# The input linear ahead of a first attention, in full precision or in three rounded passes

### Which function is being tuned?

```python
h = rmsnorm(x, norm_g[i]) * (1 + scale) + shift
hc = rmsnorm(ctx, norm_g[i]) * (1 + cscale) + cshift
a_val, a_gate, q, k, v, b_gate = jnp.split(h @ w_in, EVEN_SPLITS, axis=-1)
q = apply_rope(rmsnorm(to_heads(q, N_Q_HEADS), q_norm_g[li]), cos, sin)
k = apply_rope(rmsnorm(to_heads(k, N_KV_HEADS), k_norm_g[li]), cos, sin)
ck, cv = jnp.split(hc @ w_in[:, EVEN_SPLITS[2]:EVEN_SPLITS[4]], 2, axis=-1)
ck = rmsnorm(to_heads(ck, N_KV_HEADS), k_norm_g[li])
k_all = jnp.concatenate([ck, k], axis=1)
v_all = jnp.concatenate([cv, to_heads(v, N_KV_HEADS)], axis=1)
y = even_mix(a_val, a_gate, q, b_gate, k_all, v_all, pool_w[li], pool_scale[li], ev_w_out[li])
x = x + gate * y
```

### What does the change do?

The token linear splits the normalised x and each weight tile into a rounded part (ACT) and the rest (DVE for x, GpSimd for the weights), and adds three products: high by high, high by low, low by high. The low part of x is written over x, and that of the weights over the ring's tile, so x is read from memory again at the start of attention. The four context tiles, still in full precision, come first, in banks of their own; the first is ahead of the turn of the gate rows. The two value tiles are worked together, 256 columns wide, with the tokens as the stationary side.

```diff
-        ("ev_in", 24, 24),
+        ("ev_in", 24, 20),
...
-    XT_ = sb("resid", KB * T)
-    WR = sb("w_ring", RING * TILE)
+    with ExitStack() as f32_use:
+        XT_ = f32_use.enter_context(nc.sbuf_tensor("resid", [P, KB * T], F32))
+        WR = f32_use.enter_context(nc.sbuf_tensor("w_ring", [P, RING * TILE], F32))
+
+    XLOW = ctx.enter_context(nc.sbuf_tensor("resid_low", [P, KB, T], F32R))
+    WLOW = ctx.enter_context(nc.sbuf_tensor("w_ring_low", [P, RING, KB, P], F32R))
...
+        def part_high(a_, k):
+            wait(a_, "scaled", k + 1)
+            nc.scalar.activation(dst[:, k, :], src[:, k, :], ACT.Identity, bias=shift(k)).then_inc(n_sem["shifted"], 1)
+
+        def part_scale(k):
+            nc.vector.scalar_tensor_tensor(src[:, k, :], src[:, k, :], gain(k), rinv[:, :], ALU.mult,
+                                           ALU.mult).then_inc(n_sem["scaled"], 1)
+
+        def part_low(v_, k):
+            wait(v_, "shifted", k + 1)
+            nc.vector.scalar_tensor_tensor(XLOW[:, k, :], src[:, k, :], shift(k),
+                                           dst[:, k, :].bitcast(F32), ALU.add, ALU.subtract).then_inc(h_lo, 1)
...
-    EV = ([("val", 0), ("val", 1), ("gate", 0), ("gate", 1), ("k", 0), ("k", 1), ("kctx", 0), ("kctx", 1),
-           ("v", 0), ("v", 1), ("vctx", 0), ("vctx", 1)] + [("q", i) for i in range(6)]
-          + [("bgate", i) for i in range(6)])
+    EV = ([("vctx", 0), ("vctx", 1), ("kctx", 0), ("kctx", 1), ("val", 0), ("val", 1), ("gate", 0), ("gate", 1),
+           ("k", 0), ("k", 1), ("v", 0), ("v", 1)] + [("q", i) for i in range(6)] + [("bgate", i) for i in range(6)])
+    N_CTX = 4
+    hw_hi, hw_lo = sem("ev_w_hi"), sem("ev_w_lo")
+    ctx_out, v_half, x_back = sem("ctx_out"), sem("v_half"), sem("x_back")
+    PTB_, PTA_ = (t[:, :, :, :].rearrange("p a k t -> p (a k t)") for t in (PTB, PTA))
+    WHI = [t[:, at_:at_ + 2 * TILE].rearrange("p (i k n) -> p i k n", i=2, k=KB)
+           for t, at_ in ((PTB_, KB * T + A_Q), (PTA_, A_S0 + 2 * T + 4 * H - 12800))]
+    HPARTS = [PTB[:, 0], XLOW]
...
-        after = h0_done + [(mod_done, 3)]
-        done = pairs_done(PLAN["ev_in"], 24) + [(e_head, N_ROT), (pool_mix, 2), (e_qn, len(SEGS))]
+        after = ctx_done + [(h_lo, KB), (mod_done, 3)]
+        done = pairs_done(PLAN["ev_in"], 20) + [(e_head, N_ROT), (pool_mix, 2), (e_qn, len(SEGS))]
+
+        def weight_high(a, j):
+
+            a.wait_ge(w_full[slot(EvIn.st, j)], 16 * loads(EvIn.st, j))
+            nc.scalar.activation(WHI[j >= 12][:, j % 2], W[:, slot(EvIn.st, j)], ACT.Identity).then_inc(hw_hi, 1)
+
+        def weight_low(g, j):
+
+            g.wait_ge(hw_hi, j - N_CTX + 1)
+            nc.gpsimd.tensor_tensor(WLOW[:, slot(EvIn.st, j)], W[:, slot(EvIn.st, j)],
+                                    WHI[j >= 12][:, j % 2].bitcast(F32), ALU.subtract).then_inc(hw_lo, 1)
+
+        def sums(j, seg, w):
+
+            kind, i = EV[j]
+            return PS[:, 6 + i, 0:w] if kind == "kctx" else PS[:, 2 * pair(EvIn.st, j - N_CTX) + seg, 0:w]
+
+        def context(p, j):
+
+            kind, i = EV[j]
+            st = EvIn.st
+            wait_tile(p, st, j)
+            for k in range(KB):
+                if kind == "kctx":
+                    mm = nc.tensor.matmul(PS[:, 6 + i, 0:CTX], W[:, slot(st, j), k, :], CTN[:, k, :],
+                                          start=(k == 0), stop=(k == KB - 1))
+            for tb in range(CTX // P if kind == "vctx" else 0):
+                for k in range(KB):
+                    mm = nc.tensor.matmul(PS[:, 2 + i, tb * P:(tb + 1) * P], CTN[:, k, tb * P:(tb + 1) * P],
+                                          W[:, slot(st, j), k, :], start=(k == 0), stop=(k == KB - 1))
+            mm.then_inc(w_done[slot(st, j)], 1)
+
+        def linear(p, j, between):
+
+            st = EvIn.st
+            p.wait_ge(hw_lo, j - N_CTX + 1)
+            if j == N_CTX + 1:
+                p.wait_ge(ctx_out, 2)
+            wait_pair(p, st, j - N_CTX)
+            w = [WHI[j >= 12][:, j % 2], WLOW[:, slot(st, j)]]
+            for k in range(KB):
+                if j == N_CTX:
+                    p.wait_ge(h_lo, k + 1)
+                for h in range(2):
+                    for q, (a, b) in enumerate(((0, 0), (0, 1), (1, 0))):
+                        mm = nc.tensor.matmul(PS[:, 2 * pair(st, j - N_CTX) + h, :], w[a][:, k, :],
+                                              HPARTS[b][:, k, h * H:(h + 1) * H],
+                                              start=(k + q == 0), stop=(k == 7 and q == 2))
+                if k == 1:
+                    between(j)
+            mm.then_inc(w_done[slot(st, j)], 1)
+
+        def values(p, j, between):
+
+            st = EvIn.st
+            s = slot(st, j)
+            p.wait_ge(hw_lo, j + 1 - N_CTX + 1)
+            for x in range(2):
+                wait_pair(p, st, j - N_CTX + x)
+            w = [WHI[0], WLOW[:, s:s + 2]]
+            for tb in range(8):
+                out_ = PS[:, 2 * pair(st, j - N_CTX + tb // 4) + tb % 4 // 2, tb % 2 * 256:tb % 2 * 256 + 256]
+                for k in range(KB):
+                    for q, (a, b) in enumerate(((0, 0), (0, 1), (1, 0))):
+                        h = HPARTS[b][:, k, tb * P:(tb + 1) * P]
+                        if (tb, k, q) == (7, 7, 2):
+                            for x in range(2):
+                                nc.tensor.matmul(out_[:, x * P:(x + 1) * P], h, w[a][:, x, k, :], start=False,
+                                                 stop=True, skip_group_check=True).then_inc(w_done[s + x], 1)
+                        else:
+                            mm = nc.tensor.matmul(out_.rearrange("p (x n) -> p x n", x=2), h, w[a][:, :, k, :],
+                                                  start=(k + q == 0), stop=(k == 7 and q == 2),
+                                                  skip_group_check=True)
+                if tb == 0:
+                    between(j + 1)
+                if tb == 3:
+                    mm.then_inc(v_half, 1)
 
         def pe(p):
-            st = EvIn.st
-            wait_done(p, EvIn.after)
-            p.wait_ge(tab_in, 96)
+            wait_done(p, ctx_done)
 
             def heads(j):
 
 
+                if segs_of(j - 1) and segs_of(j - 1)[0][0] == 0:
+                    p.wait_ge(mod_done, 3)
                 for g, _, h, w, _r in segs_of(j - 1):
                     p.wait_ge(e_sq, g + 1)
                     if g >= 2:
@@ -627,46 +725,81 @@
                                          AR[:, QN + (r % 2) * H:QN + (r % 2) * H + w],
                                          start=True, stop=True).then_inc(e_rot, 1)
 
-            for j, (kind, i) in enumerate(EV):
-                src = CTN if kind in ("kctx", "vctx") else HT
-                width = CTX if kind in ("kctx", "vctx") else T
-                if kind in ("v", "vctx"):
-
-                    wait_tile(p, st, j)
-                    wait_pair(p, st, j)
-                    s, b = slot(st, j), 2 * pair(st, j)
-                    for tb in range(width // P):
-                        for k in range(KB):
-                            mm = nc.tensor.matmul(PS[:, b + tb // 4, (tb % 4) * P:(tb % 4 + 1) * P],
-                                                  src[:, k, tb * P:(tb + 1) * P], W[:, s, k, :],
-                                                  start=(k == 0), stop=(k == KB - 1))
-                        if tb == 0:
-                            heads(j)
-                    mm.then_inc(w_done[s], 1)
-                else:
-                    matmul_tile(p, st, j, j, src, width=width, 
-                                between=lambda k: heads(j) if k == 1 else None)
+            EvIn.context(p, 0)
+            Setup.turn(p, range(16, 24))
+            for j in range(1, N_CTX):
+                EvIn.context(p, j)
+                heads(j)
+            for j in range(N_CTX, len(EV)):
+                if j == N_CTX + 4:
+                    p.wait_ge(tab_in, 96)
+                if EV[j] == ("v", 0):
+                    heads(j)
+                    EvIn.values(p, j, heads)
+                elif EV[j][0] != "v":
+                    EvIn.linear(p, j, heads)
...
+            X0.part_high(a, 0)
+            X0.part_high(a, 1)
+            context_values(0)
+            X0.part_high(a, 2)
+            context_values(1)
+            X0.part_high(a, 3)
+            EvIn.weight_high(a, 4)
+            X0.part_high(a, 4)
+            EvIn.weight_high(a, 5)
+            wait_sums(a, st, 2)
+            squares(2)
+            X0.part_high(a, 5)
+            X0.part_high(a, 6)
+            wait_sums(a, st, 3)
+            squares(3)
+            X0.part_high(a, 7)
+            roots(2)
+            roots(3)
+            for j in range(N_CTX, len(EV)):
                 kind, i = EV[j]
-                wait_sums(a, st, j)
-                pr = pair(st, j)
+                if EV[j] == ("v", 0):
+                    a.wait_ge(v_half, 1)
```

(101 more changed lines are left out.)

### What does the profiler show before the change?

One profiled execution on the slowest core, in us unless ns is written; L12 is line 12 of the kernel. 1 busy time (PEld: TensorE's weight loads), 2 busy tenths in 40 slices (PEclk: granted clock), 3 DMA queues, 4 the chain that ended last, 5 costly groups with the idle time before them and its releaser, 6 DMA issues.

```text
span 4568.5 us, 49640 instructions
## 1 busy us (share of the span) xinstructions
PE 4219.7 (92%) x19244; PEld 3003.0 (66%) x19244; DVE 1905.3 (42%) x2169; ACT 1230.9 (27%) x1869; POOL 1400.6 (31%) x974
## 2 busy tenths in 40 slices
PE   7999998899999998956999999998999989999997
PEld 3645774345655565445888888886666668888886
DVE  2252661314566665285144314323443456323322
ACT  3111330212121211122133213223544544223222
POOL 2110000001101101873234444443444444444443
PEclk8999999999999999977999999999999999999998
DMA  5110003300000001172122232232000022222232
GB/s 206 47 33 23 0 0 145 117 23 20 20 24 20 19 14 61 35 125 56 51 83 94 97 100 97 96 101 98 23 20 24 24 79 92 96 97 97 96 101 101
DMA packets 107396, 303.06 MB, mean 66 GB/s; under 512 B 16868, under 2 KB 34559, under 8 KB 106928
## 3 DMA queue, kind: packets, MB, share of 16 engines
q1 hardware_dynamic: 94752, 264.14, 18.2%
q0 software_dynamic: 5024, 22.63, 1.3%
q10 hardware_dynamic: 7472, 14.22, 0.8%
HBM read 277.62 MB, written 20.97 MB: 65 GB/s over the span
## 4 chain that ended last, share of the span: by engine, by line
PE 61%; issue 17%; POOL 11%; DVE 8%; ACT 2%; DMA 1%; POOLq 0%; ACTq 0%; DVEq 0%; SPq 0%
PE banks L270 21%; PE banks L284 15%; PE banks L2667 6%; POOL w_parts L255 6%; PE banks L1323 4%; PE banks L823 3%; PE banks L1350 2%; PE banks L2741 2%; DVE neg_max L902 2%; PE banks L2770 1%; PE banks L2757 1%; PE banks L1304 1%; PE banks L640 1%; DMA w_ring<-in_weights 1%; PE banks L1144 1%
## 5 line engine op out<-in xcount | busy, mean ns | idle before, releaser
L255 POOL TENSOR_TENSOR w_parts<-w_ring,w_parts 128x1024 fp32r<-128x1024 f32 x344 | 835.2, 2429 | 1129.2 <-ACT w_parts L248 1129.2
L270 PE MATMUL banks<-x_high,w_parts 128*128 128x512 f32 x2944 | 912.5, 390 | 0.0
L284 PE MATMUL banks<-hidden,w_ring 128*128 128x512 f32 x1728 | 772.6, 602 | 36.3 <-DMA w_ring<-in_weights 19.7
L248 ACT ACTIVATE w_parts<-w_ring 128x1024 fp32r<-128x1024 f32 x344 | 364.5, 1060 | 1291.6 <-PE banks L270 1284.1
L270 PEld LDWEIGHTS banks<-x_high,w_parts 128*128 128x128 f32 x2944 | 552.9, 188 | 116.8 <-issue 2.2
L284 PEld LDWEIGHTS banks<-hidden,w_ring 128*128 128x128 f32 x1728 | 326.2, 192 | 447.9 <-issue 426.0
L270 PE MATMUL banks<-x_low,w_parts 128*128 128x512 f32 x1472 | 573.0, 389 | 0.0
L270 PE MATMUL banks<-hidden_high,w_parts 128*128 128x512 f32 x1600 | 482.0, 391 | 6.0 <-POOL w_parts L255 6.0
L2875 DVE TENSOR_TENSOR_SCAN arena<-arena,flags 128x128 f32<-128x128 f32 (+3 forms) x192 | 229.6, 1199 | 286.6 <-ACT arena L2816 285.2
L270 PEld LDWEIGHTS banks<-hidden_high,w_parts 128*128 128x128 f32 x1600 | 301.7, 189 | 70.8 <-POOL w_parts L255 6.8
L270 PEld LDWEIGHTS banks<-x_low,w_parts 128*128 128x128 f32 x1472 | 276.4, 188 | 59.4 <-issue 1.9
(11 more groups left out here) (387 smaller groups left out, 5418.2 us busy)
## 6 DMA issues: line engine op xcount, KB each, us to landing
w_ring<-in_weights SPq DMA_DIRECT2D x460, 512.0 KB, 3.4
resid<-in_xT ACTq DMA_DIRECT2D x2, 2048.0 KB, 25.5
arena<-in_fn_seq POOLq DMA_DIRECT2D x1, 4096.0 KB, 17.0
resid_spill<-resid POOLq DMA_DIRECT2D x1, 4096.0 KB, 12.3
hidden<-resid_spill POOLq DMA_DIRECT2D x1, 4096.0 KB, 13.8
s_in<-hidden SPq DMA_DIRECT2D x4, 1024.0 KB, 9.3
hidden<-s_in SPq DMA_DIRECT2D x32, 128.0 KB, 6.0
hidden<-s_out SPq DMA_DIRECT2D x4, 1024.0 KB, 4.9
```

Of the source, the lines that this page charges most:

```text
L248: nc.scalar.activation(WP[:, g % 2, 0, :], WR[:, (g % RING) * TILE:(g % RING + 1) * TILE], ACT.Identity).then_inc(w_hi, 1)
L255: nc.gpsimd.tensor_tensor(WP[:, g % 2, 1, :], WR[:, (g % RING) * TILE:(g % RING + 1) * TILE], WP[:, g % 2, 0, :].bitcast(F32), ALU.subtrac ...
L270: mm = nc.tensor.matmul(PS[:, bank + h // H, :], w[a][:, k % KB, :], srcs[b][:, k, at + h:at + h + H], start=(first and i + q == 0), stop= ...
L284: mm = nc.tensor.matmul(PS[:, b + h // H, 0:w], W[:, s, k, :], src[:, k, h:h + w], start=(k == 0), stop=(k == KB - 1))
```

### How fast was the old version?

| what | value |
|---|---|
| time, median of 3 runs | 4570.91 us (4568.09 to 4571.06) |
| profiled execution, time | 4570.35 us |
| profiled execution, span | 4568.5 us |
| PE busy | 4219.7 us, 92% of the span |
| PE weight load busy | 3003.0 us, 66% |
| DVE busy | 1905.3 us, 42% |
| ACT busy | 1230.9 us, 27% |
| POOL (GpSimd) busy | 1400.6 us, 31% |
| chain of waits, by engine | PE 61%, issue 17%, POOL 11%, DVE 8% |
| mean granted clock of PE | 0.966 of full speed |

### Faster or slower?

Change in run time: -1.1%.

The changed kernel took 4518.25 us (median of 4 runs, 4516.43 to 4522.35) against 4569.5 us for the kernel before on the same chip: a ratio of 0.9889, 95% interval 0.9873 to 0.9905, or 51 us less.

A forecast was written before the change was run, and what follows sets the result against it. TensorE was taken to set the pace in the linear ahead of attention; 52 + 5 + 4 + 7 - 4 = 64 us less gave 4507 us, range 4492 to 4531 us.

The forecast's parts named there:

- fewer passes on TensorE: In the linear ahead of attention, three rounded passes of 16 products take 10.8 us a tile against 13.73 us in full precision.
- The full tiles: Token linear's 18 tiles of 512 wide products: rounded ones at 0.226 us each give back 2.9 us a tile, 52 us.
- The value tiles: Two tiles before attention: about 28.6 us becomes 192 products 256 wide, expected 24 us (22 to 43 us), so 5 back.
- The gap behind the keys: Around DVE's reciprocals at 165.25 us: some 7 us goes; late weight parts ahead of the value products add 4 us.
- The start: First full tile at 90 us, against 94.5 us with its context work before it: 4 us gained.
- DVE's chain just fits: For query tiles, DVE's reciprocals and products, with ACT's squares and roots, last about 13.5 us within TensorE's 14.3 us period.
- Hidden work and x read back: Weight parts, ACT 1.06 us and GpSimd 2.43 us a tile, hide beside 10.8 us; reading x back lies under attention.

### Why was the prediction right, and where its terms were off?

The forecast was 4507 us, 64 us less, and 4492 to 4531 us as the range. Measured were 4518.25 us, 51 us less. The direction and the main cause held; the time came out 11 us above the forecast, and the gain 13 us smaller.

**The main cause: fewer passes on TensorE.** With the new order but the plain products put back, the kernel took 4573.72 us; with three rounded products 4518.25 us. A full tile went from 13.73 to 11.19 us and eighteen of them gave 45.7 us. The 0.858 us of a 512 wide plain product in this trace are 3.7 times the 0.233 us of a rounded one, so three rounded products save about a fifth and not a quarter. The Trainium skill, page "FP8 and Floating Point Precision", section "TensorE Precision Notes", has true FP32 as four passes through the array; the trace's 3.7 is near that and not equal to it.

**The full tiles, 52 us forecast, 45.7 us measured.** The rounded product was sized at 0.226 us, as the later stages of the same kernel run it. In this stage it took 0.233 us, at the full granted clock (1.00) and without gaps. Over 864 products that is 6 us, half of the error. Why this stage's product takes 0.007 us more than those of the later stages, no run here shows.

**The value tiles, 5 us forecast, 3.1 us measured.** The estimate of about half a wide product for a 256 wide one was right: 0.120 us for each of the 167 products behind 178 us, which would make 23 us for the 192, against 24 us forecast. The tiles took 25.5 us, for 24 of the products ran at half clock, which cost 2.2 us.

**The gap behind the keys: 7 us back and 4 us added were forecast; 6.9 us back and 9.2 us added were measured.** This is the step that failed in kind. The forecast said that the old gap goes, and that a new one comes from the late low parts of the value tiles' weights. The gap did not go: TensorE still waits there for the banks of the last key tile. Before, it stopped for 4.0 us, and the products behind the stop ran slowly (granted clock 0.54), 2.9 us more. The forecast read its 7 us off the two reciprocals of DVE on the chain, but TensorE was still at work until 169.66 us, 4.4 us after the first of them began, and it named no slow products. That its size came out was luck. After, TensorE waited 2.6 us and 6.6 us in the same place. In the 6.6 us it waited for DVE: both pairs of banks are asked for before the first value product, and the second is held by the last key tile until its head norm (two reciprocals of 3.35 us and two multiplications) is through, 12.7 us after the tile's end. The value tiles' low parts were ready 3.5 us after it. With the banks taken one by one, the rotary swap moved behind the first half of the value products and nothing done to the weights, the 6.6 us disappeared and the stretch from the keys to the queries took 31.0 us instead of 40.1 us. A stop also has a price behind it: TensorE had stood still for 6.56 us, and its next 5.1 us ran at the lower level of 1.2 GHz, with a granted clock of 0.51. The Trainium skill, page "TensorE: Matmul & The Clock Gate", part 1, describes a gate that falls to half rate when the engine idles and rises again with work; the trace agrees.

**The start, 4 us forecast, about 4 us in the profiled run, by other terms.** The first full tile was put at 90 us and stood at 88.65 us. The forecast set against this 94.5 us, the 76.66 us of before with the context work in front; its own 16 us for that work give 92.7 us. In the trace of before the context work takes 14.9 us at the full clock (6.9 us for the keys, 7.1 us for the values, 0.9 us for the head norm's sums), and 0.4 us of it still stands behind the first token product after, so the move is worth 76.66 + 14.5 - 88.65 = 2.5 us. Another 1.9 us come from the clock: the first token products before ran at a granted clock of 0.51, those after at the full one (12 in 2.79 us, 0.233 us each). This is one run's number. In the profiled runs of the five kernels with the new order the first token product came at 88.65, 90.47, 92.72, 94.78 and 96.28 us. The time until x had landed, ahead of any of this, went with it in the main (19.97, 22.33, 22.61, 24.15 and 23.82 us). The kernel before loaded x in 22.02 us; the run nearest to that, with 22.33 us, started at 90.47 us, which leaves 0.7 us of the 2.5 us.

**DVE's chain just fits: right.** It was put at 13.5 us against a tile period of 14.3 us. In the trace TensorE's period is 14.6 us and no query tile waits. With one of three products left out, the period stopped at 12.8 us, DVE was busy for 12.58 us of it and TensorE waited for it. So DVE's pace is 12.8 us, 1.8 us under TensorE's.

**Hidden work and x read back: right but for one place.** ACT and GpSimd are busier by 17 and 51 us, and TensorE never waits for the weights' parts themselves. But behind the last key tile ACT rounds two tiles' weights ahead of that tile's squares, and these TensorE waited for: 2.6 us, and 0.7 us with the squares put first. As DVE's wait then grew from 6.6 to 7.7 us, only 0.8 us came of it. From the first product of the scores to the end the span is 4158.7 us before and 4154.9 us after, and between 4153.8 and 4156.9 us in the four kernels of the experiments; reading x back under attention costs nothing that shows.

The terms as measured, 45.7 + 3.1 + 2.5 + 1.9 + 6.9 - 9.2, give 50.9 us; attention starts 50.1 us sooner. Of the 13 us that the forecast had too much, the rate of the rounded product is 6 us, the longer waits behind the keys 5 us and the value tiles' slow products 2 us.

### What carries over to other kernels?

Replacing a plain float32 product by three rounded ones is worth about a fifth of TensorE's time for these products, if a second and a third engine have room for the parts; price it by the rounded rate, and see how near the next engine's pace lies, since one more saving of this kind would have met DVE here after 1.8 us a tile. When two tiles are merged into one, look at what both their buffers still hold: taking the second pair of banks half a tile later was worth 9 us. A reciprocal on the chain of waits is not yet a stop of TensorE: read the stop from TensorE's own waits, and add what the slow products behind it cost. A reordering that puts work in front of a wait is worth measuring alone; here, with the work on the parts beside it, it gave nothing.

### What did the runs show of the hardware that was not expected?

The same form of rounded product, 128 by 128 with 512 columns, ran at 0.226 us each in later stages and at 0.233 us in this one, both gapless and at the full granted clock. And kernels with one and the same beginning reached the same instruction at times up to 7.6 us apart in their profiled runs (88.65 and 96.28 us), which is as much as the largest effect that the two edits behind the keys were to show (7 to 9 us) and more than the smaller one (2.1 us); the length of the stretch in the trace told them apart, the totals did not.
